# A chunk-end product one tile later, and the second softmax's factor formed on GpSimd

## What was changed

VectorE's step for a differential pair was reciprocal, a small product (reciprocal times minus lambda times the first sum) and the wide share. Now VectorE forms the reciprocal (inverse), GpSimd the small product (factors), and VectorE waits for it before the share. Between the two VectorE copies the output of pair s-5, which it did before tops at the start of the step. This holds for steps 1 to 17, where pair s-1 is a differential one; there are outputs to copy from step 5 on. In the hybrid layer chunk_ends, its copies and the counts kept by ScalarE move from tile (1, 0) to tile (1, 1), and the scan's steps are dealt out anew, from tile (1, 2) on. The declaration of two semaphore names aside, this is all of it:

```diff
@@ -942,9 +942,22 @@
                     nc.gpsimd.tensor_scalar(S, S, st[:, 4:5], None, ALU.mult).then_inc(
                         sems["scaled"], T.up("scaled"))
 
+            def factors(pairs):
+
+                for s, p in enumerate(pairs):
+                    T.saw("inverse")
+                    pool.wait_ge(sems["inverse"], T.at("inverse"))
+                    st = stat[0:p.nq, (s + LAG) % RING]
+                    nc.gpsimd.tensor_scalar(st[:, 6:7], p.den(st, 0), lam_neg[0:p.nq], st[:, 5:6], ALU.mult,
+                                            ALU.mult).then_inc(sems["factor"], T.up("factor"))
+                    if s < len(later):
+                        later[s]()
+
+            later = []
             before_even_out = even_in.count + even_last.count + 1
             before_odd_out = sum(x.count for x in order[:order.index(odd_out)]) + 1
             lows(0, before_even_out)
+            factors(A_PAIRS)
             normalise(B_PAIRS, len(A_PAIRS))
             lows(before_even_out, before_odd_out)
             normalise(C_PAIRS, 0)
@@ -1583,7 +1596,7 @@
                         group_scores(n - 1)
                     if x == 2 and n:
                         turn_probs(n - 1)
-                    if (n, x) == (1, 0):
+                    if (n, x) == (1, 1):
                         chunk_ends()
                     if n == 5 and x:
                         ssm_outputs(x - 1)
@@ -2297,10 +2310,10 @@
                         if n:
                             copy_values(n - 1)
                             group_exponentials(n - 1)
-                        if n == 1:
-                            for _ in range(2):
-                                others(T, "t_")
-                                others(T, "o_")
+                    if (n, x) == (1, 1):
+                        for _ in range(2):
+                            others(T, "t_")
+                            others(T, "o_")
                     if x == 1:
                         rotate(n)
                         if n == 0:
@@ -2572,12 +2585,19 @@
                                                stat[0:p.nq, (s + LAG) % RING, o:o + 1]).then_inc(
                             sems["s_stored"], T.up("s_stored"))
 
-                def shares(s):
+                def inverse(s):
                     p = pairs[s]
                     st = stat[0:p.nq, (s + LAG) % RING]
                     T.saw("exp", 2)
                     dve.wait_ge(sems["exp"], T.at("exp"))
+                    v.reciprocal(st[:, 5:6], p.den(st, 1)).then_inc(sems["inverse"], T.up("inverse"))
+
+                def shares(s):
+                    p = pairs[s]
+                    st = stat[0:p.nq, (s + LAG) % RING]
                     if not p.differ:
+                        T.saw("exp", 2)
+                        dve.wait_ge(sems["exp"], T.at("exp"))
                         v.reciprocal(st[:, 4:6], st[:, 2:4]).then_inc(sems["recip"], T.up("recip"))
                         for a in p.carry:
                             v.tensor_scalar(a.dest, a.dest, a.squares, None, ALU.mult).then_inc(
@@ -2589,8 +2609,8 @@
                         v.tensor_scalar(S, S, st[:, 5:6], None, ALU.mult).then_inc(sems["probs"], T.up("probs"))
                         return
                     S = [probs_1[0:p.nq, (s + LAG) % RING, o, 0:p.width] for o in range(2)]
-                    step(v.reciprocal(st[:, 5:6], p.den(st, 1)))
-                    step(v.scalar_tensor_tensor(st[:, 6:7], st[:, 5:6], lam_neg[0:p.nq], p.den(st, 0), ALU.mult, ALU.mult))
+                    T.saw("factor")
+                    dve.wait_ge(sems["factor"], T.at("factor"))
                     v.scalar_tensor_tensor(S[1], S[1], st[:, 6:7], S[0], ALU.mult, ALU.add).then_inc(
                         sems["probs"], T.up("probs"))
 
@@ -2614,7 +2634,8 @@
 
                 last_output = None
                 for s in range(n + LAG + 1):
-                    if 0 <= s - LAG - 1 < n:
+                    second = 0 < s <= n and pairs[s - 1].differ
+                    if 0 <= s - LAG - 1 < n and not second:
                         outputs(s - LAG - 1)
                         if pairs[s - LAG - 1].differ and not pairs[s - LAG].differ:
                             last_output = s
@@ -2630,6 +2651,10 @@
                     rooted = last_output and s >= last_output + 4
                     if rooted and s > last_output + 4 and s - 2 < n:
                         shares(s - 2)
+                    if second:
+                        inverse(s - 1)
+                        if s > LAG:
+                            outputs(s - LAG - 1)
                     if not rooted and 0 <= s - 1 < n:
                         shares(s - 1)
                     if last_output and s == last_output + 2:
@@ -3410,14 +3435,14 @@
                     if x == 0 and n:
                         others(T, "t_")
                         group_tops(n - 1)
-                        if n == 1:
-                            keep_ends()
+                    if (n, x) == (1, 1):
+                        keep_ends()
                     if x == 2 and n:
                         probs_turned(n - 1)
                     if (n, x) == (0, 1):
                         invert_root_h()
-                    if 1 <= n <= 4 and (n, x) != (1, 0):
-                        for _ in range(((0, 8, 8), (4, 7, 7), (9, 10, 10), (7, 4, 4))[n - 1][x]):
+                    if 1 <= n <= 4 and (n, x) > (1, 1):
+                        for _ in range(((0, 0, 9), (6, 9, 9), (9, 10, 10), (9, 7, 4))[n - 1][x]):
                             next(scanning, None)
                     if n == 5:
                         if x == 0:
```

More of the change, by code:

```diff
@@ L487, in transposed_blocks_program @@
             "gate", "gated", "mixed_hi", "mixed_lo",
-            "negmax", "exp", "recip", "eps_rows", "scaled", "probs", "p_full", "p_stored", "metas",
+            "negmax", "exp", "inverse", "factor", "recip", "eps_rows", "scaled", "probs", "p_full", "p_stored", "metas",
             "dve", "act",
```

## What the kernel has to compute

```python
# differential attention, per head and block of 128 queries
s = jnp.einsum('bqhcd,bshcd->bhcqs', qb, k) * scale + bias[None, :, None]
p = jax.nn.softmax(s, axis=-1)
attn = p[:, :, 0] - lam * p[:, :, 1]
out = jnp.einsum('bhqs,bshv->bqhv', attn, v)
...
# state-space model: the state at each step, by an associative scan
_, _, h_re, h_im = lax.associative_scan(_complex_affine_combine, (ar, ai, bu_re, bu_im), axis=1)
y = C_re h_re - C_im h_im + D * u      # in words: the real part of C h, plus D u
```

## The kernel as it stood

| | before |
|---|---|
| measured, median of 3 | 2124.36 us |
| the profiled execution: own time, span | 2126.04 us, 2124.2 us |
| TensorE (PE) busy | 2109.9 us (99%) |
| VectorE (DVE) busy | 1127.6 us (53%) |
| ScalarE (ACT) busy | 818.2 us (39%) |
| GpSimd (POOL) busy | 873.1 us (41%) |
| granted TensorE clock, mean | 0.998 of full |

### Profiler output for the unedited kernel

The page is one execution under the profiler, slowest core; times in us unless marked ns, Lnnn a source line. Parts: engine busy times, 40 slices in busy tenths (PEclk is TensorE's granted clock), DMA queues, the critical chain, the costliest instruction groups (busy, mean ns, idle before and its releaser), DMA issues.

```text
span 2124.2 us, 33781 instructions
## 1 busy us (share of the span) xinstructions
PE 2109.9 (99%) x13386; PEld 1804.1 (85%) x13386; DVE 1127.6 (53%) x1701; ACT 818.2 (39%) x1362; POOL 873.1 (41%) x379
## 2 busy tenths in 40 slices
PE   9999999999999999999999999999999999999998
PEld 9987899999999777888888788888887788888887
DVE  6678766525632476420333579566774644543125
ACT  5258544223323584421333323344433432322224
POOL 3313434434444554444444433243444444444442
PEclk9999999999999999999999999999999999999999
DMA  6610245343434403333333465233233233333331
GB/s 178 168 56 2 56 140 144 90 120 103 137 90 134 133 2 92 97 95 94 92 96 94 134 130 153 79 86 86 86 88 95 87 112 89 99 89 92 89 101 66
DMA packets 375411, 210.77 MB, mean 99 GB/s; under 512 B 26659, under 2 KB 367876, under 8 KB 374392
## 3 DMA queue, kind: packets, MB, share of 16 engines
q1 hardware_dynamic: 364974, 192.61, 31.8%
q10 hardware_dynamic: 10314, 16.41, 2.8%
HBM read 196.97 MB, written 15.40 MB: 100 GB/s over the span
## 4 chain that ended last, share of the span: by engine, by line
PE 59%; issue 27%; POOL 12%; DVE 0%; ACT 0%; DMA 0%; POOLq 0%; SPq 0%; DVEq 0%; ACTq 0%
PE acc L1097 15%; PE acc L1098 15%; PE acc L1099 15%; POOL w_lo L919 12%; PE acc L1185 3%; PE ops L1254 2%; PE tps L1194 1%; PE acc L979 1%; PE ops L1248 1%; PE acc L980 1%; PE acc L981 1%; PE tps L1157 1%; DMA xin<-in_x 0%; PE ops L1409 0%; SPq L740 0%
## 5 line engine op out<-in xcount | busy, mean ns | idle before, releaser
L919 POOL TENSOR_TENSOR w_lo<-raw,w_hi 128x1024 fp32r<-128x1024 f32 x326 | 800.1, 2454 | 1126.5 <-ACT w_hi L1731 1116.0
L1731 ACT ACTIVATE w_hi<-raw 128x1024 fp32r<-128x1024 f32 x325 | 344.5, 1060 | 1005.5 <-PE acc L1099 985.7
L1097 PE MATMUL acc<-hr_hi,w_hi 128*128 128x512 f32 x1056 | 421.4, 399 | 0.1
L1099 PE MATMUL acc<-hr_hi,w_lo 128*128 128x512 f32 x1056 | 417.7, 396 | 0.0
L1098 PE MATMUL acc<-hr_lo,w_hi 128*128 128x512 f32 x1056 | 417.6, 395 | 0.0
L1097 PE MATMUL acc<-hn_hi,w_hi 128*128 128x264 f32 (+1 forms) x840 | 246.7, 294 | 0.0
L1099 PE MATMUL acc<-hn_hi,w_lo 128*128 128x264 f32 (+1 forms) x840 | 244.2, 291 | 0.0
L1098 PE MATMUL acc<-hn_lo,w_hi 128*128 128x264 f32 (+1 forms) x840 | 244.2, 291 | 0.0
L1097 PEld LDWEIGHTS acc<-hr_hi,w_hi 128*128 128x128 f32 x1056 | 198.5, 188 | 48.6 <-issue 1.1
L1099 PEld LDWEIGHTS acc<-hr_hi,w_lo 128*128 128x128 f32 x1056 | 198.4, 188 | 47.9
L1098 PEld LDWEIGHTS acc<-hr_lo,w_hi 128*128 128x128 f32 x1056 | 198.5, 188 | 47.3 <-issue 0.7
(11 more groups left out here) (486 smaller groups left out, 3755.6 us busy)
## 6 DMA issues: line engine op xcount, KB each, us to landing
raw<-in_w_up SPq DMA_DIRECT2D x64, 512.0 KB, 4.0
raw<-in_w_down SPq DMA_DIRECT2D x64, 512.0 KB, 3.9
raw<-in_w_in SPq DMA_DIRECT2D x56, 512.0 KB, 3.8
raw<-in_w_ffn_gate SPq DMA_DIRECT2D x22, 512.0 KB, 3.7
raw<-in_w_ffn_up SPq DMA_DIRECT2D x22, 512.0 KB, 3.8
raw<-in_w_in_even SPq DMA_DIRECT2D x18, 512.0 KB, 7.1
raw<-in_w_ffn_down SPq DMA_DIRECT2D x16, 512.0 KB, 3.8
raw<-in_w_in_odd SPq DMA_DIRECT2D x10, 512.0 KB, 5.4
```

The lines of the kernel that those rows point to most:

```text
L919: nc.gpsimd.tensor_tensor(w_lo[:, part], raw[:, slot], w_hi[:, part].bitcast(F32), ALU.subtract).then_inc(sems["lo"], T.up("lo"))
L1097: mm(out, w_hi[:, part, w0 + k, :], xh, start=s0, stop=False)
L1099: ins = mm(out, w_lo[:, part, w0 + k, :], xh, start=False, stop=s1)
L1731: fn(w_hi[:, n % 2], raw[:, n % 4], ACT.Copy).then_inc(sems["hi"], T.up("hi"))
```

## Measured

Run time went up by 1.4%.

The changed kernel takes 2153.54 us (median of four runs, 2151.43 to 2155.98) against 2124.24 us before: ratio 1.0138, 95% interval 1.0124 to 1.0152. It is 29.3 us slower; the forecast was 2145 us with a range up to 2152.

The account below looks back on a forecast made before the run. The prediction took TensorE, busy 99% of the span, as the bound, so only waits in its queue count. It summed 2124.4 + 22.1 - 1.6 = 2144.9 us and predicted 2145 us, range 2140 to 2152.

Parts of the forecast that it names:

- the direction: Whole kernel: slower by over 0.2%, chance 0.90; within 0.2%, 0.06; faster by over 0.2%, 0.04.
- The loop of the pair: Differential pairs: with the copy after the reciprocal, 4.42 us instead of 2.72 in 13 steps, +22.1 us.
- The small product on GpSimd: Differential pairs: taking it off VectorE is worth little, since scores to tops to scores already fills the 2.72 us period.
- The step that failed: Hybrid layer: later chunk ends remove TensorE's 1.6 us wait for u_chunk; scan steps dealt out anew stay off the path.
- a term of nothing: Hybrid layer: the scan's steps dealt out anew stay off the path, so nothing was added to the sum.
- a lower granted clock: TensorE after the new idle stretches: could add some microseconds; no separate chance given.

## Afterwards

### Why the direction was right and the size too small

**The main cause.** The change put VectorE's copy of an old output behind its work on the newest scores, while TensorE's in-order queue waits for that copy ahead of the next values. The differential pair went from 2.72 to 4.27 us and TensorE waited 20.3 us in 13 steps; the stage after the attention began 20.9 us later. With the copy alone put back ahead of the scores' work the kernel took 2132.94 us instead of 2153.54. With the copy left late and only TensorE's wait for the bank moved one step on, so that no values stood behind it, it took 2132.43 us and the pair 2.71. Both take the loss away from opposite sides of the same wait. This wait makes 20.9 of the 26.9 us between the two profiles; the scan's steps in the hybrid layer make the rest.

**The loop of the pair.** The forecast added up, from one start of TensorE's scores to the next, scores to reciprocal 2.56, reciprocal 0.19, copy 0.28, signal 0.08, values to scores 1.31, in all 4.42 us. In the trace these are 2.56 (152.11 to 154.67), 0.08 until the copy starts (154.75), 0.32 until the values start (155.07) and 1.31 (156.38): 4.27 us. The copy, which does not need the reciprocal's result, starts 0.08 us behind it; the 0.19 of the forecast is the distance to a product that does need it. This term was forecast at 22.1 us and measured at 20.9; it held, and so did its mechanism.

**The small product on GpSimd.** Forecast: worth little, hidden in the slack. It takes 0.34 us there, and in the changed kernel VectorE waits 0.29 us for it without TensorE's noticing. With the copy put back the wait is 0.48 us and the pair 2.77 instead of 2.72 us; the difference between that kernel (2132.94) and the one with only the state-space part of the change (2131.72) is 1.2 us, with no overlap between their runs: the whole price of the exchange, for no gain. The forecast's verdict held, but its reason is not shown. It said that the single banks, scores to maxima to next scores, fill the 2.72 us. TensorE's own matmuls fill them as well: before the change it was busy for almost the whole stretch of these pairs (47.95 us of 49.00), and it waited for the maxima only twice, 1.6 us in all. From the start of the values to the next scores it took 1.31 us before, and the same 1.31 us in the changed kernel, where the maxima had long been stored. A shorter step of VectorE could win at most the 1.05 us that are left in this stretch:

```profile
130.00:179.00 49.00, 47.95 (x502) 38.80 (x501) 45.55 (x140) 39.68 (x125) 0.00 (x0) 1.00 0.02 6
```

**The step that failed.** The forecast said that the later chunk ends save 1.6 us and that the scan's steps dealt out anew stay off the path, a term of nothing for which it gave no reason. The saving came: from the scores of the first group to those of the second TensorE needed 26.86 us before (1242.93 to 1269.79) and 25.15 after (1263.75 to 1288.90), 1.7 less. The term of nothing is what failed. In the changed kernel the new deal cost 2.9 us before the scores of the third group, 2.8 before those of the fifth, and 1.7 at the lower clock between them, 7.3 us in all. With the saving and small differences the stretch cost +5.8 us in the profile instead of -1.6. The attention's 20.9 us and these 5.8 make 26.7 of the 26.9 by which the spans differ; the sum had 20.5. The medians differ by 29.3 us, 2.4 more, because the profiled execution of the kernel before lay 1.8 us above its median and that of the changed kernel 0.7 below. The part of the change that touches the state-space model, put alone on the kernel before, made it 6.8 us slower (2131.72 against 2124.91).

VectorE is 53% busy over the span, which looks like room for a few more steps. But in this stretch it was busy 7.67 us of 7.90 before a critical moment, and 12.42 of 12.80 behind it, as two windows of the kernel before show:

```profile
1282.50:1290.40 7.90, 7.90 (x46) 6.81 (x45) 7.67 (x10) 2.98 (x4) 2.74 (x2) 1.00 1.07 294
1290.80:1303.60 12.80, 12.80 (x60) 10.42 (x58) 12.42 (x31) 3.52 (x10) 4.24 (x2) 1.00 0.15 43
```

The new deal gave the three tiles of the third group 6, 9 and 9 steps instead of 4, 7 and 7, and those of the fifth 9, 7 and 4 instead of 7, 4 and 4; only what lies ahead of a group's rotation, in its first two tiles, can delay its scores. The rotation of queries and keys, which TensorE needs for its scores, came 1.5 us later beside TensorE's work, and then ran against GpSimd's subtraction: 3.28 us instead of 1.21. The first wait was 2.71 us and the second 2.03, the latter behind another of 0.47 in front of the transposes. With the later place kept and a lighter deal (4 and 7 steps ahead of the third group's rotation, one wide step instead of eight ahead of the fifth's) both waits vanished and the kernel took 2125.65 us. That the collision adds to the delay is read from the traces; it was not tried by itself. By these rows about 2.1 us of the rotation's lateness is the collision and 1.5 the delay that led to it, an estimate from 1.52 us of later start and 2.07 us of longer duration.

**The clock.** The forecast named a lower granted clock after the new idle stretches of the attention as a way upward. There it did not come; the window of the changed kernel from 150 to 200 us, with TensorE busy 33.4 us of 50, has a granted clock of 1.00:

```profile
150.00:200.00 50.00, 33.40 (x350) 26.86 (x351) 27.50 (x82) 27.40 (x89) 3.78 (x11) 1.00 0.00 1
```

It came in the hybrid layer, after the single wait of 2.71 us: from the scores to the next transposes of probabilities TensorE needed 14.38 us (1312.84 to 1327.22) instead of 12.71 (1290.86 to 1303.57), 1.67 us more. The Trainium skill, in "TensorE: Matmul & The Clock Gate", Part 1, says that the throttled state is the default and that activity releases it. The trace agrees as far as it goes: 1.00 before the wait, 0.50 in a stretch after it, and 1.00 again from 1317.6 us, with TensorE at work in between.

**What stays open.** The changed kernel's runs spread over 4.6 us, those of the kernel with only TensorE's bank wait moved over 2.8. In the profile of the latter, 2128.8 us, both waits of the group scores are there and no lower clock; in that of the state-space part alone, 2130.1 us, the clock fell after the second wait. In that of the kernel with only the copy put back, 2131.1 us, it fell after the second wait too, although that wait (2.38 us) was as long as the one without a fall (2.37). The second wait of the changed kernel, 2.03 us as in the state-space part alone, brought no fall either. So the length of the wait alone does not decide it. The spread may be these falls of the clock; only one execution of each kernel has a trace, so it isn't shown.

### What to carry to other kernels

Before work is moved within an engine's step, look up who waits for it and at which place of an in-order queue that wait stands: a bank opened one step early turns a harmless delay of a copy into a stop of everything behind it. A share of 53% over the span says nothing of a stretch in which the engine is 97% busy; take the windows of exactly the tiles that get the extra work, and the distance from its last result to the reader. Count the time of the steps and not their number: here a narrow step took 0.2 us and a wide one 1 to 3. Where two edits are made together, look for the loss of each in its own place, by landmarks that both traces have.

### What the runs showed of the hardware

- VectorE's addition of two inputs in SBUF took 1.21 us when it started clear of GpSimd's subtraction, and 3.28 us when it started 0.13 us after one (1309.50, 1309.37); it ended 1.06 us after GpSimd did. In another kernel it took 3.17 us, begun 0.31 us after one, and ended 1.08 us after it. The Trainium skill, in "SBUF — State Buffer", section "SBUF: two separate sides", says that these two engines share a pair of ports as an exclusive lock: of a VectorE operation with two SBUF inputs and a GpSimd operation that reads SBUF, the one that starts first gets it and the other waits until it is through. The trace agrees for the case in which GpSimd starts first.
- Thirteen waits of some 1.5 us (the longest 2.4), one in each 4.27 us, left the granted clock at 1.00; after a wait of 2.71 us at a place that was otherwise fully busy it was 0.50. In three other kernels the same 2.71 us brought no fall. Of their later waits, 2.03 and 2.38 us brought one and 2.37 us did not; in the first kernel a later 2.03 us did not. Each fall cost about 1.7 us.
- A product of 128x1 elements took 0.34 us on GpSimd against 0.22 on VectorE, and from the start of VectorE's reciprocal to its use of the product's result went 0.64 us (154.67 to 155.31).
